# Prepare's small TensorE groups placed between the halves of the projection's sections, and the experts' outputs put back by a pure one-hot

## The chip, the cores and the metric

One core of one Trainium2 chip runs the whole program: one launch, one output. The metric is the device time in microseconds (us). Five engines work side by side, each on its own queue of instructions, served in order: TensorE (PE, with its weight loads as PEld), VectorE (DVE), ScalarE (ACT), GpSimd (POOL) and SyncE (SP), which here issues the large DMAs. They meet in semaphores: an instruction waits until a counter has reached a value.

## The reference

Two layers of a transformer with two streams, 256 latent rows and 256 context rows of 1024 features (512 rows, four tiles of 128). All arithmetic is float32.

```
for i in range(2):                                   # layers
    mod = silu(c) @ mod_w[i] + mod_b[i]              # six vectors for each stream: shift, scale, gate, twice
    h = rmsnorm(x) * (1 + scale) + shift
    p = h @ w_in[i]                                  # 2608 columns: mLSTM q, k, v, output gate, 16 gates,
                                                     # GQA q, k, v, MLA latents cq (256), ckv (128), kr (32)
    mLSTM:  q, k = silu(conv3(q, k)); gates' log-sigmoid, cumulative sums and running maxima, both ways
    GQA:    q, k normed per head and rotated; 6 heads of 64 over 2 key heads
    MLA:    q = rmsnorm(cq) @ wuq, k, v = rmsnorm(ckv) @ wukv; normed, q and kr rotated; 4 heads
    x = x + gate_a * (concat(mLSTM, GQA, MLA) @ w_out[i])
    x = x + gate_f * ffn(modulate(rmsnorm(x)))       # layer 0: dense swiglu, width 3584
                                                     # layer 1: 8 experts of width 3584, 2 per row, latent rows only
```

An expert is swiglu(x, wg, wu, wd); its output counts for a row with the softmax weight of its logit among the row's two best.

## The kernel before

**Products.** TensorE computes a float32 product of the large matrices as three products of rounded operands: each weight tile from DRAM is split by ScalarE into a rounded part (`round_tile`, line 592, W..H) and by VectorE into the rest (`rest_tile`, line 597, W..L), and `three` (lines 818 to 820) adds H x H, L x H and H x L. Small products (transposes, attention, modulation, latents) are made in full float32 in one call.

**Weight tiles.** SyncE fills a ring of six slots of 1 MB in one fixed order; a slot's next load waits for what read the slot last. In the projection the halves of a section's weights (512 input features each) go through two pairs of split buffers, A and B; in the experts through three, W0 to W2.

**A layer.** Each engine's program calls, in order, `norm`, `project`, `prepare`, `heads`, `out_project`, `norm`, and the ffn or the experts.

- `project`: seven sections of w_in's columns, W_Q, W_K, then those of ROWS_OF_W (W_AVCQ, W_CKV, W_OG, W_GQA, W_MV), each in two halves over four banks, and the sections alternate between banks 0 to 3 and 4 to 7. ScalarE and VectorE copy the results out, split the next weights, and do between them what a section makes possible: convolutions, the gates' logarithms, the norms of latents and of GQA, and VectorE the rotation. In layer 1 W_Q is computed for the 256 latent rows only.
- `prepare`: TensorE transposes latents (L920) and gates (L926), computes four modulations of the quad of `quads_in_prepare` (L842: eight products of 32 columns over two ring tiles), transposes GQA's heads (L936), multiplies the latents (L942, L945), transposes the stabilisers (L950) and the modulation rows (L853), keeps its clock up with ten products of no use (`keep_warm`, L834), waits for `mla_ready`, and transposes MLA's queries and keys (L960). VectorE meanwhile scans the gates (L1816 to L1827) and norms and rotates MLA's heads.
- `heads`: 46 units in layer 0 and 28 in layer 1, each an attention or mLSTM block of scores, a transpose and values (L984 to L1016), pipelined over the engines. Modulations of the quads of `quads_in_heads` are spread among the units (`modulation_steps`), eight in layer 0 and four in layer 1, each a product (L842) and later its turning (L853). It starts with `keep_warm` (three products) and the decay rows (L975).
- `experts`: a loop over eight experts. A turn takes 42 weight tiles of 1 MB (`tiles`: gate, up, down), 12 products each. The rows of an expert are gathered by a one-hot product (`gather`, L1135), and the outputs of the turn before are put back by `scatter` (L1142) at the first two gate and up sections: SMT (the transposed one-hot with the rows' weights) times YROW, in full float32. `SM` is made by VectorE (`one_hot`), transposed by TensorE ("ST", L1210), and copied by ScalarE. VectorE adds the banks to ACC.

Of the kernel before, what the change touches and what calls it, by code (L numbers as in the profile page):

```python
# [67 lines left out]
ROWS_OF_W = (W_AVCQ, W_CKV, W_OG, W_GQA, W_MV)  # L68
# [106 lines left out]
def plan_banks():  # L175
# [8 lines left out]
    for L in range(DEPTH):  # L184
# [3 lines left out]
        for h in range(8):  # L188
            plan.add(("conv", L, h), (h + 4) % 8)
        for s in range(len(ROWS_OF_W)):  # L190
            for t in range(NT):
                plan.add(("proj", L, s, t), 4 * ((s + 1) % 2) + t)
        for g in range(3):
            plan.add(("mlaT", L, g), g)
        for g in range(4):
            plan.add(("gateT", L, g), 4 + g)
        for q in quads_in_prepare(L):
            for i in range(4):
                plan.add(("mod", L, q, i), (i + 3) % 4)
        for g in range(4):  # L200
            plan.add(("gqaT", L, g), g)
        for t in range(NT):
            plan.add(("mlaq", L, t), 2 * (t % 2))
            plan.add(("mlakv", L, t), 2 * (t % 2) + 1)
        plan.add(("stab", L), 7)
        for q in quads_in_prepare(L):
            plan.add(("modT", L, q, 3), 6)
        for g in range(8):
            plan.add(("mlaH", L, g), (g + 4) % 8)
# [77 lines left out]
def build(nc, a, consts, out):  # L287
# [5 lines left out]
    with ExitStack() as ctx:  # L293
# [65 lines left out]
        VM = view(hT, 0, NT, LH, 64)  # L359
        CT = view(hT, 1024, 3, TOK)  # L360
# [6 lines left out]
        QR = view(bigA, 0, NT, LH, LQK)  # L367
        KR = view(bigA, 1536, NT, LH, LQK)
        rows_f = view(bigA, 3072, 2, 512)
        rows_b = view(hT, 2560, 2, 512)  # L370
        MT = view(bigB, 0, 8, TOK)
        KSQ = view(bigB, 0, NT, LH, 64)
# [6 lines left out]
        YROW = view(bigB, 3072, D)  # L379
        GM = view(bigA, 0, 2, P)  # L380
        SM = view(bigA, 256, 2, P)
        SMT = view(bigA, 512, 2, P)
# [9 lines left out]

        HH, HL = over("HH", "hT", 0, [P, KT, TOK]), over("HL", "bigB", 0, [P, KT, TOK])
        TH, TL = over("TH", "mix", 12288, [P, NT, 512]), over("TL", "spare", 0, [P, NT, 512])
        pairs = {"A": (over("WAH", "spare", 0, [P, SLOT]), over("WAL", "mix", 11456, [P, SLOT])),
# [6 lines left out]
        crow = view(spare, 0, 2, 512)  # L402
# [22 lines left out]
        MX, IDXF = tiny(8), tiny(4)  # L425
# [54 lines left out]
        loads, freed, splits = [], [], []  # L480
        used = [0]
# [4 lines left out]
        def load(src, nk, n, last, pair=None):  # L486

            if last is None:
                used[0] += 1
            free = ("product", last) if last else ("used", used[0])  # L490
            if pair is None:
                freed.append(free)
            else:
                splits.append((len(loads), pair, free))
                freed.append(("split", len(splits)))
            loads.append((len(loads) % RING, src, nk, n))
# [10 lines left out]
        for L in range(DEPTH):  # L507
            starts["in", L] = len(splits)
            for s, (c0, n) in enumerate((W_Q, W_K) + ROWS_OF_W):
                last = ("conv", L, 4 * s + 3) if s < 2 else ("proj", L, s - 2, NT - 1)  # L510
                for half in range(2):
                    load(kn(a["w_in"][L], 4 * half, 4, c0, n), 4, n, last if half else None, "AB"[half])
            for q in quads_in_prepare(L):
                load_modulation(L, q)
            load(kn(a["l_wuq"][L], 0, 2, 0, LH * LQK), 2, LH * LQK, ("mlaq", L, NT - 1))
            load(kn(a["l_wukv"][L], 0, 1, 0, 512), 1, 512, ("mlakv", L, NT - 1))
# [23 lines left out]
        first_slot = N0 % RING  # L540
# [75 lines left out]
        def ffn_split(eng, j, i):  # L616

            slot = (ffn_from + i) % RING
# [80 lines left out]
        def _(sp):  # L699
            def fill(n):  # L700
                slot, src, nk, w = loads[n]
                if n >= RING:
                    is_free(sp, freed[n - RING])
                sp.dma_start(slot_ap(slot, nk, w), src).then_inc(slot_full[slot], 16)

# [3 lines left out]
            with sp.Fori(1, NJ) as j:  # L709
                for i in range(6):  # L710
                    slot = (ffn_from + i) % RING
# [13 lines left out]
            def experts(p):  # L725
                for i in range(RING):
                    if p:
                        sp.wait_ge(split_lo, tile_no(0, NE - 1, PER - RING + i) + 1)
                    else:
                        is_free(sp, freed[N0 - RING + i])  # L730
# [22 lines left out]
        def _(pool):  # L753
# [13 lines left out]
            with nc.allow_non_contiguous_dma("small parameters"):  # L767
# [8 lines left out]
                pool.dma_start(RT[:, :, :], a["moe_router"][0].rearrange("(k p) e -> p k e", p=P)).then_inc(sem("params_loaded"), 16)  # L776
                pool.wait_ge(sem("mla_ready0"), 1)
# [6 lines left out]
                pool.memset(YACC[:, :, :], 0.0).then_inc(sem("sums_cleared"), 1)  # L784
                for n, u in enumerate([u for u in mixer_units(1) if u[0] == "M"]):
                    diagonal(1, u, n)
# [6 lines left out]
        def _(pe):  # L793
# [85 lines left out]
            def project(L):  # L879
                for c in range(2):  # L880
                    banks = [product(("conv", L, 4 * c + h)) for h in range(4)]
                    for half in range(2):
                        w = split_tile()
                        if c == 0:
                            pe.wait_ge(sem(f"features_{L}a"), 4 * half + 4)
                        for h, (o, full) in enumerate(banks):
                            for k in range(4):

                                cols = slice(h * MD, (h + 1) * MD)
                                toks = slice(conv_from(L, 4 * c), TOK)  # L890
                                x, y = (w[0][:, k, cols], w[1][:, k, cols]), features(4 * half + k, toks)
                                mm = three(o[0:MD, toks], x, y, half + k == 0, half + k == 4)
                            if half:
                                mm.then_inc(full, 1)
                        if not half:
                            mm.then_inc(tile_used, 1)
                for s, w in enumerate(ROWS_OF_W):
                    rows_product([("proj", L, s, t) for t in range(NT)], range(NT), [columns_for(L, w, t) for t in range(NT)])

            def rows_product(names, ts, columns):  # L900

                banks = [product(name) for name in names]
                for half in range(2):
                    w = split_tile()
                    for t, (o, full), cols in zip(ts, banks, columns):
                        for k in range(4):
                            mm = three(o[:, cols], features(4 * half + k, slice(t * P, (t + 1) * P)),
                                       (w[0][:, k, cols], w[1][:, k, cols]), half + k == 0, half + k == 4)
                        if half:
                            mm.then_inc(full, 1)  # L910
                    if not half:
                        mm.then_inc(tile_used, 1)

            def prepare(L):
                pe.wait_ge(sem(f"latent_ready{L}"), 1)
                for g in range(3):
# [4 lines left out]
                    mm.then_inc(full, 1)  # L921
                pe.wait_ge(sem(f"gates_ready{L}"), 1)
# [5 lines left out]
                for q in quads_in_prepare(L):  # L928
                    for i in range(4):
                        modulation(L, q, i)  # L930
# [1255 lines left out]
```

## Time and profile before

| | |
|---|---|
| three timed runs, median (lowest to highest) | 2290.88 us (2289.88 to 2293.57) |
| the profiled execution, its time | 2289.95 us |
| its span, first to last instruction | 2288.2 us |
| mean granted clock of TensorE | 0.967 of full |
| layer 0: projection, Prepare, heads | 46 to 179, to 229, to 366 us |
| layer 0: ffn | 435 to 912 us |
| layer 1: projection, Prepare, heads | 933 to 1049, to 1099, to 1195 us |
| experts, eight turns | 1262 to 2272 us |

Times in rows count from the first instruction. A granted clock of 1.00 is TensorE's 2.4 GHz, 0.50 its 1.2 GHz; a mean between them is a mixture. A busy time of matmuls is modelled: they overlap, so the distance from start to start is the safer price.

### The profile page before, as it was taken

Reading aid. Unit: us, or ns where it says so; the run is one execution under the profiler, and the core shown is the slowest. Engines: PE = TensorE matmul, PEld = TensorE weight load, DVE = VectorE, ACT = ScalarE, POOL = GpSimd, SP = SyncE. Lnnn points to the kernel's source line nnn. Section 1 sums busy time; section 2 is a strip of 40 time slices with the busy share of each in tenths; the row PEclk is TensorE's granted clock in tenths of the full one; section 3 lists DMA queues with packets and bytes.
Section 4 is the critical chain, followed back from the end, with each engine's and each line's share of the span. In section 5 each row is a group of like instructions: output and inputs, shape, how many; then the busy total and the mean of one; then the engine's idle time right before and its main releaser. Section 6 shows DMA issues by size and latency. Waiting matters only on the chain.

```text
span 2288.2 us, 28378 instructions
## 1 busy us (share of the span) xinstructions
PE 2197.9 (96%) x10529; PEld 1744.5 (76%) x10529; DVE 1463.0 (64%) x1659; ACT 1213.1 (53%) x1256; POOL 35.6 (2%) x81
## 2 busy tenths in 40 slices
PE   6999998899999999999997999999999999999997
PEld 3795666688888888796566887878888888878786
DVE  2346455633333343637355788888888988889886
ACT  3252555323222322443353777777777777777774
POOL 1000110000000000000000000000000000000000
PEclk7999899999999999999798999999999999999999
DMA  8234333222223221144133799999999999999994
GB/s 303 86 125 159 111 114 108 93 92 92 92 100 102 92 78 41 59 138 177 37 111 111 280 369 331 362 333 356 344 355 348 350 359 338 369 330 366 328 360 158
DMA packets 246723, 483.63 MB, mean 211 GB/s; under 512 B 7895, under 2 KB 21005, under 8 KB 246653
## 3 DMA queue, kind: packets, MB, share of 16 engines
q1 hardware_dynamic: 245056, 478.84, 59.2%
q10 hardware_dynamic: 972, 2.33, 0.3%
q0 software_dynamic: 624, 1.56, 0.3%
q8 instruction: 41, 0.67, 0.1%
q14 instruction: 30, 0.24, 0.0%
HBM read 481.64 MB, written 1.05 MB: 211 GB/s over the span
## 4 chain that ended last, share of the span: by engine, by line
PE 89%; DVE 5%; ACT 3%; issue 2%; DMA 1%; SPq 0%; POOL 0%; DVEq 0%; ACTq 0%; POOLq 0%
PE bank L818 24%; PE bank L820 24%; PE bank L819 24%; PE bank L1016 3%; PE bank L842 2%; PE bank L999 2%; PE bank L987 1%; DMA ring<-in_mod_w 1%; PE bank L834 1%; PE bank L1142 1%; PE bank L853 1%; PE bank L1170 1%; PE bank L989 1%; PE bank L1135 1%; PE bank L984 1%
## 5 line engine op out<-in xcount | busy, mean ns | idle before, releaser
L597 DVE TENSOR_TENSOR W2L<-ring,W2H 128x2048 fp32r<-128x2048 f32 x126 | 288.6, 2290 | 119.7 <-ACT W2H L592 119.7
L597 DVE TENSOR_TENSOR W0L<-ring,W0H 128x2048 fp32r<-128x2048 f32 x126 | 288.8, 2292 | 111.4 <-ACT W0H L592 111.4
L597 DVE TENSOR_TENSOR W1L<-ring,W1H 128x2048 fp32r<-128x2048 f32 x126 | 288.5, 2289 | 95.2 <-ACT W1H L592 95.2
L592 ACT ACTIVATE W2H<-ring 128x2048 fp32r<-128x2048 f32 x126 | 241.7, 1918 | 160.3 <-PE bank L820 154.0
L592 ACT ACTIVATE W1H<-ring 128x2048 fp32r<-128x2048 f32 x126 | 241.7, 1919 | 121.5 <-PE bank L820 121.5
L592 ACT ACTIVATE W0H<-ring 128x2048 fp32r<-128x2048 f32 x126 | 241.7, 1918 | 52.1 <-PE bank L820 52.0
L818 PE MATMUL bank<-W1H,TH 128*128 128x512 f32 x560 | 222.3, 397 | 7.4 <-DVE TL L2086 7.4
L818 PE MATMUL bank<-W2H,TH 128*128 128x512 f32 x560 | 225.1, 402 | 0.0
L820 PE MATMUL bank<-W2H,TL 128*128 128x512 f32 x560 | 218.3, 390 | 0.0
L820 PE MATMUL bank<-W1H,TL 128*128 128x512 f32 x560 | 218.2, 390 | 0.0
L819 PE MATMUL bank<-W2L,TH 128*128 128x512 f32 x560 | 218.2, 390 | 0.0
L819 PE MATMUL bank<-W1L,TH 128*128 128x512 f32 x560 | 218.1, 390 | 0.0
L818 PE MATMUL bank<-W0H,TH 128*128 128x512 f32 x448 | 179.1, 400 | 0.4 <-DVE TL L2064 0.4
L820 PE MATMUL bank<-W0H,TL 128*128 128x512 f32 x448 | 174.9, 390 | 0.0
L819 PE MATMUL bank<-W0L,TH 128*128 128x512 f32 x448 | 174.2, 389 | 0.0
L818 PEld LDWEIGHTS bank<-W1H,TH 128*128 128x128 f32 x560 | 105.1, 188 | 32.5 <-DVE W2L L597 8.9
L819 PEld LDWEIGHTS bank<-W2L,TH 128*128 128x128 f32 x560 | 105.2, 188 | 25.1 <-issue 3.8
L818 PEld LDWEIGHTS bank<-W2H,TH 128*128 128x128 f32 x560 | 105.2, 188 | 25.1 <-issue 3.9
L819 PEld LDWEIGHTS bank<-W1L,TH 128*128 128x128 f32 x560 | 105.2, 188 | 22.7 <-issue 1.4
L820 PEld LDWEIGHTS bank<-W2H,TL 128*128 128x128 f32 x560 | 105.1, 188 | 22.0
L820 PEld LDWEIGHTS bank<-W1H,TL 128*128 128x128 f32 x560 | 105.1, 188 | 22.0
L820 PEld LDWEIGHTS bank<-W0H,TL 128*128 128x128 f32 x448 | 84.1, 188 | 18.2
(331 smaller groups left out, 3959.4 us busy)
## 6 DMA issues: line engine op xcount, KB each, us to landing
ring<-in_moe_wg SPq DMA_DIRECT2D x112, 1024.0 KB, 6.5
ring<-in_moe_wu SPq DMA_DIRECT2D x112, 1024.0 KB, 6.8
ring<-in_moe_wd SPq DMA_DIRECT2D x112, 1024.0 KB, 6.8
ring<-in_mod_w SPq DMA_DIRECT2D x48, 1024.0 KB, 7.1
ring<-in_ffn_wg SPq DMA_DIRECT2D x14, 1024.0 KB, 5.0
ring<-in_ffn_wu SPq DMA_DIRECT2D x14, 1024.0 KB, 5.0
ring<-in_ffn_wd SPq DMA_DIRECT2D x14, 1024.0 KB, 5.0
ring<-in_w_in SPq DMA_DIRECT2D x16, 768.0 KB, 4.4
```

Source lines behind the costliest of these rows:

```text
L592: act.activation(hi, raw, ACT.Copy).then_inc(split_hi, 1)
L597: dve.tensor_tensor(lo, raw, hi.bitcast(F32), ALU.subtract).then_inc(split_lo, 1)
L818: pe.matmul(o, x[0], w[0], start=start, stop=False)
L819: pe.matmul(o, x[0], w[1], start=False, stop=False)
L820: return pe.matmul(o, x[1], w[0], start=False, stop=stop)
L834: pe.matmul(o[:, 0:n], ident, cst[:, 0:n], start=True, stop=True)
L842: mm = pe.matmul(o[32 * k:32 * k + 32, :], cwide[:, 4 * half + k, :], w[:, k, :], start=half == 0, stop=half == 1)
L853: mm = pe.matmul(o[:, at:at + 2], rows[:, i, k * P:(k + 1) * P], cst[:, C_QUADS:C_EARLY], start=True, stop=True)
L984: mm = pe.matmul(to, QK[0:MD, h, rows], QK[0:MD, 4 + h, 0:nk], start=True, stop=True)
L987: mm = pe.matmul(to, GT[p, h % 3, rows], GT[p, 3, 0:nk], start=True, stop=True)
L999: mm = pe.transpose(o[:, b * P:(b + 1) * P], PA[:, i % 2, b * P:(b + 1) * P], ident)
L1016: mm = pe.matmul(o[:, x * n:(x + 1) * n], PT[i % 2][:, at:at + P], v, start=b == 0, stop=b == nb - 1)
```

## The change

1. `prepare` is gone as a stage. The sections now come in the order W_CKV, W_AVCQ, W_GQA, W_OG, W_Q, W_K, W_MV, and between the two halves of a section TensorE does one small group: in GQA the latent transposes, in OG the products of the latents, in Q the transposes of the gates, in K those of GQA, in MV those of the stabilisers. MLA's transposes follow MV. A section's results and the group inside it use different four banks.
2. ScalarE's and VectorE's `project` are written out as one list each, with the weight splits (`split(n)`) between the steps of the old `prepare`. ScalarE takes the copies of MLA's keys and values from VectorE and copies the gates out of the banks; GpSimd copies the rotated keys.
3. The projection's weights use two ring slots; the other four hold WAL, the latents' transposes and weights, MLA's queries and keys, and the rows of the gates. The latents' weights are loaded behind the first section's.
4. The quad of modulation that stood in `prepare` goes to `quads_in_heads`; the ten clock-keeping products go, and those ahead of the heads become one.
5. The experts' outputs are weighted when they are copied out (YH by ScalarE, the rest YL by VectorE), and `scatter` is two products of rounded operands with a one-hot of zeros and ones. SM is gone: "ST" transposes GM, and two products of one column give each slot its weight (WSLOT).

```diff
-ROWS_OF_W = (W_AVCQ, W_CKV, W_OG, W_GQA, W_MV)
+ROWS_OF_W = (W_CKV, W_AVCQ, W_GQA, W_OG, W_MV)
+SECTIONS = (W_CKV, W_AVCQ, W_GQA, W_OG, W_Q, W_K, W_MV)
+LOW_BANKS = (W_AVCQ, W_OG, W_K)
 def quads_in_prepare(layer):
-    return [1]
+    return []
 def quads_in_heads(layer):
-    return [(0, 2), (1, 0)] if layer == 0 else [(1, 2)]
+    return [(0, 1), (0, 2), (1, 0)] if layer == 0 else [(1, 1), (1, 2)]
...
 # SyncE, behind a load n that is in aside (the second half of W_CKV)
+                    for k in range(2):
+                        sp.dma_start(prep[L].wq[k], a["l_wuq"][L, k * P:(k + 1) * P, :]).then_inc(sem(f"latent_weights{L}"), 16)
+                    sp.dma_start(prep[L].wkv, a["l_wukv"][L]).then_inc(sem(f"latent_weights{L}"), 16)
...
 # TensorE
             def project(L):
+                for w in SECTIONS:
+                    if w in (W_Q, W_K):
+                        c = 0 if w == W_Q else 1
+                        banks = [product(("conv", L, 4 * c + h)) for h in range(4)]
+                        conv_half(L, c, banks, 0)
+                        (turn_gates if w == W_Q else turn_gqa)(L)
+                        conv_half(L, c, banks, 1)
+                        continue
+                    s = ROWS_OF_W.index(w)
+                    banks, columns = [product(("proj", L, s, t)) for t in range(NT)], [columns_for(L, w, t) for t in range(NT)]
+                    if w == W_CKV:
+                        pe.wait_ge(sem(f"features_{L}a"), 4)
+                    rows_half(banks, range(NT), columns, 0)
+                    if w == W_CKV:
+                        pe.wait_ge(sem(f"features_{L}a"), 8)
+                    if w == W_GQA:
+                        turn_latents(L)
+                    if w == W_OG:
+                        from_latents(L)
+                    if w == W_MV:
+                        turn_stabilisers(L)
+                    rows_half(banks, range(NT), columns, 1)
+                turn_mla(L)
...
-                keep_warm(("mlaH", L, 0), 10)
...
             def heads(L):
-                keep_warm(("C", L, 0, 0), 3)
+                keep_warm(("C", L, 0, 0), 1)
...
                 def scatter(i, b, n):
-                    pe.matmul(o[:, :], SMT[:, t, :], YROW[:, 512 * c:512 * (c + 1)], start=True, stop=True).then_inc(full, 1)
+                    pe.matmul(o[:, :], SMT[:, t, :], YH[:, 512 * c:512 * (c + 1)], start=True, stop=False)
+                    pe.matmul(o[:, :], SMT[:, t, :], YL[:, 512 * c:512 * (c + 1)], start=False, stop=True).then_inc(full, 1)
...
                             for t in range(2):
-                                mm = pe.transpose(o[:, t * P:(t + 1) * P], SM[:, t, :], ident)
+                                pe.transpose(o[:, t * P:(t + 1) * P], GM[:, t, :], ident)
+                            for t in range(2):
+                                mm = pe.matmul(o[:, 2 * P:2 * P + 1], GM[:, t, :], WTOK[:, t, :], start=t == 0, stop=t == 1)
...
 # VectorE, project, from the output gates on
+                split(8)
+                rows_out(W_OG)
+                gates(L)
+                split(9)
+                rope(lambda t: PG[:, t, :].rearrange("p (h d) -> p h d", d=AD), AD, C_COSA, C_SINA, 8,
+                     lambda i: SQ[:, i, :].rearrange("p (h d) -> p h d", d=AD))
+                then(dve.tensor_copy(den[:, 0:1], grs[:, 16:17]))
+                dve.tensor_copy(den[:, 1:2], grs[:, 16:17]).then_inc(sem(f"gqa_ready{L}"), 1)
+                stabiliser_rows(L, 0)
+                split(10)
+                mla_means(L)
+                outer_taps(0)
+                split(11)
+                rstd(L, "mla", grs[:, 0:48])
...
+                stabiliser_rows(L, 1)
+                split(12)
...
+                outer_taps(1)
+                split(13)
...
 # VectorE, experts
-                dve.memset(YROW[:, :], 0.0)
-                dve.memset(SMT[:, :, :], 0.0).then_inc(sem("moe_cleared"), 1)
+                dve.memset(YH[:, :].bitcast(F32), 0.0)
+                dve.memset(YL[:, :].bitcast(F32), 0.0)
+                dve.memset(SMT[:, :, :].bitcast(F32), 0.0).then_inc(sem("moe_cleared"), 1)
...
+                        if (m, j) == ("d", NJ - 1):
+                            b, n = moe_at(p, e, "Y", c)
+                            dve.wait_ge(sem("rows_rounded"), e * 2 + (p * NE * 2 + c + 1))
+                            cols = slice(512 * c, 512 * (c + 1))
+                            dve.scalar_tensor_tensor(out=YL[:, cols], in0=bank[b][:, :], scalar=WSLOT[:, :],
+                                                     in1=YH[:, cols].bitcast(F32), op0=ALU.mult, op1=ALU.subtract).then_inc(bank_free[b], 1)
```

## Rows read from the trace of the kernel before

**Rows 1.** The page: busy share of each engine; one of the costliest groups (mean ns).
```profile
PE 2197.9 (96%) x10529; PEld 1744.5 (76%) x10529; DVE 1463.0 (64%) x1659; ACT 1213.1 (53%) x1256; POOL 35.6 (2%) x81
...
L592 ACT ACTIVATE W1H<-ring 128x2048 fp32r<-128x2048 f32 x126 | 241.7, 1919 | 121.5 <-PE bank L820 121.5
```

**Rows 2.** Windows of both layers: width, busy us of each engine, PEclk, DMA share, GB/s.
```profile
46.00:179.20 133.20, 132.07 (x687) 113.46 (x686) 68.04 (x115) 52.27 (x62) 0.00 (x0) 0.98 0.31 101
179.20:226.00 46.80, 42.70 (x234) 24.94 (x232) 30.44 (x78) 15.51 (x27) 0.00 (x0) 0.89 0.54 194
226.00:366.00 140.00, 134.12 (x798) 88.81 (x796) 73.75 (x256) 72.93 (x184) 13.60 (x40) 0.91 0.34 121
1049.20:1096.00 46.80, 42.85 (x234) 24.93 (x232) 29.56 (x76) 15.40 (x27) 0.00 (x0) 0.89 0.54 194
1096.00:1195.00 99.00, 94.69 (x485) 58.78 (x484) 45.96 (x142) 47.27 (x104) 6.79 (x20) 0.84 0.24 86
```

**Rows 3.** The chain of waits, Prepare and heads of layer 0: start, us, what.
```profile
183.16 1.90 PE bank L842 x16
185.48 7.52 DMA ring<-in_mod_w
...
194.98 3.61 PE bank L936 x16
...
208.62 3.66 PE bank L853 x32
212.28 10.39 PE bank L834 x20
222.67 3.50 PE bank L960 x32
226.16 2.58 PE bank L834 x6
...
239.44 3.57 PE bank L842 x16
...
257.85 1.85 PE bank L842 x16
```

**Rows 4.** Windows, one turn of the experts' loop.
```profile
1366.68:1492.80 126.12, 125.20 (x576) 102.67 (x575) 108.93 (x69) 94.03 (x69) 0.00 (x0) 1.00 0.97 350
```

**Rows 5.** Timelines of TensorE (W_Q, layer 1) and VectorE (layer 1): start, us.
```profile
933.30 0.33 PE L818 MATMUL bank<-HH,WAH 128*96 128x256 f32 x1 [0.63 <-DVE HL L1678]
...
945.41 0.39 PE L818 MATMUL bank<-HH,WAH 128*96 128x512 f32 x1
...
1014.97 0.22 DVE L1739 TENSOR_TENSOR mix<-mix,gains 128x64 f32<-128x64 f32 x1
...
1017.33 0.26 DVE L1749 SCALAR_TENSOR_TENSOR mix<-mix 128x16 f32<-128x16 f32 x2 [1.84 <-ACT mix L1398]
...
1045.09 0.90 DVE L1727 TENSOR_TENSOR scr<-mix,cst 128x128 f32<-128x128 f32 x4
...
1049.13 0.69 DVE L1732 TENSOR_TENSOR mix<-mix,scr 128x512 f32<-128x512 f32 x1
...
1051.48 1.21 DVE L1816 TENSOR_TENSOR_SCAN bigA<-cst,bank 4x512 f32<-4x512 f32 x1 [0.35 <-PE bank L926]
...
1055.89 0.68 DVE L1827 TENSOR_TENSOR bigA<-bigA 4x512 f32<-4x512 f32 x1
```

**Rows 6.** Timelines of three engines at the start of a turn of the experts' loop.
```profile
1391.70 1.28 ACT L592 ACT_TABLE_LOAD   x1 [0.39 <-PE bank L820]
...
1398.65 2.29 DVE L597 TENSOR_TENSOR W1L<-ring,W1H 128x2048 fp32r<-128x2048 f32 x1 [0.82 <-ACT W1H L592]
...
1393.92 0.39 PE L820 MATMUL bank<-W1H,TL 128*128 128x512 f32 x1
1394.15 1.02 PE L1142 MATMUL bank<-bigB,bigA 128*128 128x512 f32 x2
...
1395.24 0.40 PE L819 MATMUL bank<-W2L,TH 128*128 128x512 f32 x1
```

More of the change, by code:

```diff
@@ L879, in project @@
             def project(L):
[L880 to L896, printed above, removed]
@@ new lines, in project, with conv_half @@
+                turn_mla(L)
+            def conv_half(L, c, banks, half):
+                w = split_tile()
+                for h, (o, full) in enumerate(banks):
+                    for k in range(4):
+                        cols = slice(h * MD, (h + 1) * MD)
+                        toks = slice(conv_from(L, 4 * c), TOK)
+                        x, y = (w[0][:, k, cols], w[1][:, k, cols]), features(4 * half + k, toks)
+                        mm = three(o[0:MD, toks], x, y, half + k == 0, half + k == 4)
+                    if half:
+                        mm.then_inc(full, 1)
+                if not half:
+                    mm.then_inc(tile_used, 1)
@@ new lines, in rows_half @@
+            def rows_half(banks, ts, columns, half):
+                w = split_tile()
+                for t, (o, full), cols in zip(ts, banks, columns):
+                    for k in range(4):
+                        mm = three(o[:, cols], features(4 * half + k, slice(t * P, (t + 1) * P)),
+                                   (w[0][:, k, cols], w[1][:, k, cols]), half + k == 0, half + k == 4)
+                    if half:
+                        mm.then_inc(full, 1)
+                if not half:
+                    mm.then_inc(tile_used, 1)
@@ L903, in rows_product, with turn_latents @@
                 for half in range(2):
[L904 to L914, printed above, removed]
+                    rows_half(banks, ts, columns, half)
+            def turn_latents(L):
                 pe.wait_ge(sem(f"latent_ready{L}"), 1)
@@ new lines, in project @@
+                then(ins)
+                stabiliser_rows(L, 1)
+                split(12)
+                for t in range(NT):
+                    ins = dve.tensor_tensor(here.QR[:, t], here.QR[:, t], gains[:, L, G_LQ:G_LQ + LQK].unsqueeze(1).broadcast_to([P, LH, LQK]), ALU.mult)
+                then(ins)
+                outer_taps(1)
+                split(13)
+                rope(lambda t: here.QR[:, t, :, 64:96], ROPE, C_COSL, C_SINL, LH,
+                     lambda i: SQ[:, i, 0:128].rearrange("p (h d) -> p h d", h=LH))
@@ new lines, in project @@
+                dve.tensor_copy(den[:, 0:1], grs[:, 0:1]).then_inc(sem(f"mla_ready{L}"), 1)
+                dve.wait_ge(sem(f"out_gate{L}"), 1)
+                gate = PMO[:, query_tiles(L)[0]:NT, 0:MW]
+                dve.tensor_tensor(gate, gate, gains[:, L, G_M:G_M + MW].unsqueeze(1).broadcast_to([P, len(query_tiles(L)), MW]), ALU.mult)\
+                    .then_inc(sem(f"gate_scaled{L}"), 1)
+                rows_out(W_MV)
+                for g in range(1, 8, 2):
+                    o, free = take_out(dve, ("mlaH", L, g))
+                    dve.tensor_copy(MT[0:LQK, g, :], o[0:LQK, :]).then_inc(free, 1)
```

505 lines of the change are left out of this document (266 added, 239 removed).

## The prediction

> **What bounds the kernel now.** I read the page first: TensorE is busy for 96% of the span, VectorE for 64%, ScalarE for 53% [rows 1]. A busy share is a mean over stages, so I then read the stages by windows [rows 2]: the projection (46 to 179 us in layer 0) runs TensorE without a gap at a granted clock of 0.98, while VectorE works 68 of 133 us and ScalarE 52. Prepare, behind it, takes 46.8 us in each layer; the reader is to see that its clock is 0.89 and VectorE idle for a third of it. The heads (226 to 366 and 1096 to 1195 us) are TensorE's again, 134 of 140 us busy, at 0.91 and 0.84. The chain of waits then says what Prepare's time is made of [rows 3]: a DMA of modulation weights of 7.52 us, 10.39 us of products that only keep the clock up (L834), and groups that depend on VectorE. Last, one turn of the experts' loop [rows 4]: TensorE is busy 125.2 of 126.1 us at full clock, but the DMA engines are too, at 0.97 of their time.
>
> **Prepare taken apart.** From the end of the projection (179.2) to the first decay row (226.16 + 2.58 = 228.7) are 49.5 us. I go through what leaves that path.
> - Ten clock-keeping products, 10.39 us, and two of the three ahead of the heads, 2/3 of 2.58 = 1.7 us [rows 3]. Both go.
> - Four modulations run from 183.16 to 194.98, 11.8 us, with a DMA wait inside [rows 3]. In the heads one takes 1.85 us, so four are 7.4: 4.4 us of waiting go. The 7.4 us and the turning of the four rows, 3.66 us, are not saved: they move into the heads, where TensorE is the bound, and cost the same there.
> - The 16 transposes of L936 take 3.61 us, the 32 of L960 take 3.50 [rows 3]: half the clock after the DMA wait. Between full-clock products they should take 1.8, so 1.8 us go.
> - VectorE's late last copy of the projection's values (0.6 us, the difference of 183.16 - 179.2 = 4.0 to 28 transposes at 0.11 = 3.1, rounded down) goes.
> Sum: 10.4 + 1.7 + 4.4 + 1.8 + 0.6 = 18.9 us a layer. What stays on the path: the latent transposes, 8.6 us of latent matrices, gates, GQA and stabilisers now stand between the halves of the sections, at the same price as before, and the MLA transposes (3.50 us) still follow the last section, since nothing of the projection is left behind them.
>
> **Whether the halves cover the groups.** Each group now waits for what VectorE and ScalarE make of an earlier section, and both queues are served in order: a late step holds the weight split behind it, and that holds TensorE. I walked both queues through both layers with the durations of the trace. In layer 0 every split is there before its half begins; the nearest is the first half of K, some 4 us early. In layer 1 Q is projected for 256 columns only, and its section takes 945.41 - 933.30 = 12.1 us [rows 5], stalls of about one us in it, instead of some 22. With 16 gate transposes at 0.11 us (1.75) TensorE wants K some 13.2 to 13.9 us after the last output-gate product. VectorE has to do, one after the other: the last copy and the gates, 0.6 + (1017.33 + 0.26 - 1014.97) = 3.2; wait for ScalarE's rounding of the second half of Q, 1.92 x 1536/2048 = 1.4 [rows 1], and take the rest, 2.29 x 1536/2048 = 1.7 [rows 6]; the GQA rotation, 1045.09 to 1049.82, 4.7; its two flags, 0.4; the forward stabilisers, 1051.48 to 1056.57, 5.1 [rows 5]; the rest of K, 1.7. Together 18.2 us: TensorE waits 4.3 to 5.0 us; I take 4.5, and 2 for a half clock behind it, as after the DMA wait of Prepare (1.8 above). Layer 1 then gains 18.9 - 6.5 = 12.4 us. What is late next there is the backward stabilisers; they are wanted a section later, and K (22 us) covers them.
>
> **Start of layer 0.** The first split shrinks from 1536 to 640 columns and stands ahead of the features on ScalarE and VectorE: 896/2048 x (1.92 + 2.29) = 1.8 us earlier. In layer 1 the features wait for transposes, so nothing is gained there. Layer 0: 18.9 + 1.8 = 20.7 us.
>
> **Queues that are passed.** The projection's loads now share two ring slots. A section's half is fetched when the same half of the section before is split. The slowest DMA of the chain, 7.52 us for the rest of a megabyte [rows 3], is more than any of these tiles of 0.75 MB or less should need, and at least 10 us of products lie between a split and the use of the next tile in its slot: covered; without cover some 7 us a time. On SyncE's queue the modulation loads of the heads now stand behind the last projection product, because the first takes the slot of that product's weights. The MLA transposes (3.5 us) and what lies between the first decay row and the first modulation (239.44 - 228.7 = 10.7, less a unit as it comes one earlier) stand before their use, 11 to 14 us against the 7.52 of the same row: covered, some 7 us a layer if not. GpSimd gets four small copies of keys a layer, ready a hundred us before they are wanted: nothing.
>
> **The experts.** In front of a scatter one product starts 0.23 us after the other (1393.92, 1394.15); behind it the next but one starts at 1395.24 [rows 6]. So one scatter in full fp32 costs 1395.24 - 1394.15 - 0.23 = 0.87 us. Two products with rounded operands cost 2 x 0.23 = 0.45: 0.41 us saved, four times a turn, 1.65 us. Against it stand two products of one column, for the weight of each slot: the nearest row are those of two columns, 32 pieces in 3.66 us, four pieces: 0.46 us. But the first two scatters stand behind the loop's start, where ScalarE loads two tables. Its chain from 1391.70 ends in VectorE's rest at 1398.65 + 2.29 = 1400.94. TensorE wanted that tile two dozen products and a scatter later, at 1395.24 - 0.23 + 24 x 0.23 + 0.87 = 1401.4; with two shorter scatters at 1400.6, and some 0.1 us goes from VectorE's end to its start. So half of the first 0.82 us, and a little, turns into a wait: 0.5. A turn gains 1.65 - 0.5 - 0.46 = 0.69 us, eight turns 5.5. VectorE's new step per half of the output (0.7 us, as other two-input steps of 512 columns) waits for ScalarE's copy, and the next expert's split is queued behind it; VectorE is idle for 17 of 126 us in a turn [rows 4], most of it in waits for ScalarE ahead of a split, into which these steps fall; without that cover they would cost their 1.4 us a turn. One more clearing of 1024 columns before the loop costs about 1.1 (half of 2.29): 4.4 us net. At the end the new step and the shorter scatters cancel. Bounds: zero, and 8 x (1.65 - 0.46) = 9.5.
>
> **Sum.** 20.7 + 12.4 + 4.4 = 37.5 us. The profiled execution took 2289.95 us around a span of 2288.2; its time is 0.93 below the median of the three runs (2290.88), so it is a fair base: 2289.95 - 37.5 = 2252 us.
>
> **Rivals.**
> - *The projection loses its clock* (the one on the other side). TensorE now changes banks and waits at six places a layer. The heads, a stretch of small groups with short waits, are at 0.91 and 0.84 though busy for 96% [rows 2]. If the new projection (146 us in layer 0, 132 in layer 1) fell from 0.98 to 0.91, it would lose 278 x 0.98/0.91 - 278 = 21 us: 2274. At 0.84 it loses 46: 2299, slower. It decides at 0.87. Against it: the projection's own changes of banks cost no clock before, the groups are 1 to 9 us of matrix work between 5 to 11 us of dense products, and in my walk they wait nowhere but before K.
>  The Trainium skill, TensorE: Matmul & The Clock Gate, section "A second HAM failure mode: psum-queue depth-cycling", says that an engine which idles briefly between groups of products, bank after bank, has its clock move between half and full. The heads here agree with it (0.84 in a stretch with 95.7% busy); the projection before does not show it. By that rule the change would end where the rival above does, at 2274 to 2299 us.
> - *VectorE's queue is later than I think.* It takes over 30 us a layer from Prepare into the projection [rows 2]. If both layers wait 5 us at K, and 5 more at the last section with 2 of clock each time, 37 shrinks by 4 x 7 - 6.5 to 16: 2274. For it speaks that each step hangs on two queues; against it, 98 us of work in 146.
> - *Modulations in the heads run at half clock.* Of the heads' modulations one took 3.57 us and one 1.85 [rows 3]. If all eight that move do the former, 8 x 1.7 = 14 us go: 2266.
> - *The experts are bound by DMA* (0.97 busy [rows 4]): the 4.4 us vanish, 2257. Against it: in the same loop the load queue waits for VectorE to free a slot, and ScalarE for TensorE, not for data.
> - *More than forecast*: no stall in layer 1 (6.5), all of the scatters' 9.5 us, and modulations that fill the 6 us in which the heads now wait: 2252 - 6.5 - (9.5 - 1.1 - 4.4) - 6 = 2236.
>
> **Chances.** The forecast within 10 us (DMA-bound experts in it) 0.56; more than that 0.08; VectorE late 0.14; half-clock modulations 0.09; the clock of the projection 0.13, of which a third lies between 2270 and 2280, a sixth within the bound of no change, the rest above. 0.2% of the time is 4.6 us, about what a measurement of this kernel can tell from no change. Faster 0.89, same 0.03, slower 0.08. The range takes in the two ends worked out above but the clock's: 2236 to 2277.
>
> **What would show it.** In the changed profile: no L834 run of ten, the four modulations of each Prepare among the heads' units; from the end of the features to the first decay row some 147 us in layer 0 and 138 in layer 1; one wait of TensorE of 4 to 5 us in layer 1 before the first half of K, on VectorE's rest, and none like it in layer 0; heads longer by 11 us a layer; an expert's turn 0.7 us shorter, with a new short wait for VectorE at the second section. Wrong would be: waits of TensorE at several groups, a projection below 0.95 of clock, a first modulation that waits for its DMA, or a turn that stays at 126.1.

## The result, and the profile after

The changed kernel takes 2274.57 us (median of four runs, 2271.32 to 2276.65), the kernel before 2290.38 beside it: a ratio of 0.993 [0.991, 0.995] (in brackets, here and below, the 95% interval of the ratio to the kernel before, run beside it). It is faster, by 16 us where 38 were forecast. The profiled execution is one of 2276.65 us with a span of 2274.8 and a mean granted clock of 0.958; before it was 0.967. Further runs of the same kernel (experiment 5) gave 2270.1 us, from 2252.43 to 2274.82.

The busy shares of the page say nothing of it; this line answers to the first of [rows 1]:
```profile
PE 2188.2 (96%) x10513; PEld 1758.0 (77%) x10513; DVE 1463.7 (64%) x1646; ACT 1224.4 (54%) x1290; POOL 37.6 (2%) x89
```
The stages do. Windows of TensorE, cut at the first product of each projection, the first decay row and the end of the heads of both layers, and the experts; columns: window, width, busy us, PEclk, DMA share, GB/s. The kernel before:
```profile
50.79:228.67 177.88, 173.78 (x910) 0.97 0.35 119
228.67:368.86 140.19, 133.86 (x809) 0.91 0.34 121
...
933.30:1098.55 165.25, 160.77 (x911) 0.96 0.38 128
1098.55:1196.13 97.58, 93.27 (x489) 0.84 0.25 87
...
1262.46:2288.15 1025.69, 1005.62 (x4600) 1.00 0.94 336
```
The changed kernel, cut at the same places:
```profile
49.45:208.08 158.63, 158.38 (x790) 0.93 0.21 67
208.08:356.31 148.23, 143.22 (x905) 0.94 0.58 205
...
923.06:1077.37 154.31, 148.83 (x791) 0.89 0.21 69
1077.37:1191.16 113.79, 109.32 (x585) 0.82 0.54 193
...
1258.06:2274.85 1016.79, 996.39 (x4633) 1.00 0.95 339
```
The five widths change by -19.3, +8.0, -10.9, +16.2 and -8.9 us, -14.8 in all. The reader should also multiply each width by its clock, which gives roughly the time that the stage would take at full clock (roughly, as waits do not scale and the clock is given to two digits): -25.0, +11.8, -21.3, +11.3, -8.9, together -32.1. So most of the work that the forecast saw go did go (by this estimate), and some 17 us came back as a lower clock. In layer 0's projection TensorE is busy for 158.38 of 158.63 us, and the clock is nevertheless 0.93.

Where it is lost is seen in short windows at the start of both projections:
```profile
50.00:55.00 5.00, 5.00 (x25) 0.50 0.00 0
...
65.00:70.00 5.00, 5.00 (x26) 0.50 0.52 198
70.00:75.00 5.00, 5.00 (x22) 0.70 0.09 9
75.00:80.00 5.00, 5.00 (x31) 1.00 0.55 201
...
920.00:923.00 3.00, 1.31 (x8) 0.98 0.31 116
923.00:926.00 3.00, 2.94 (x14) 0.50 0.02 5
...
938.00:945.00 7.00, 7.00 (x33) 0.50 0.44 149
```
and in the timeline of TensorE, layer 0, at the first product of each half of the first section (160 columns), of the second (384) and of the third:
```profile
49.45 0.47 PE L856 MATMUL bank<-WAH,HH 128*128 128x160 f32 x1 [0.27 <-DVE HL L1757]
...
59.76 0.41 PE L856 MATMUL bank<-WBH,HH 128*128 128x160 f32 x1
...
70.00 0.60 PE L856 MATMUL bank<-WAH,HH 128*128 128x384 f32 x1
...
88.08 0.39 PE L856 MATMUL bank<-WAH,HH 128*128 128x512 f32 x1
```
The same section in the kernel before, where it stood behind a 384-column one (the third row begins the section after it):
```profile
112.58 0.23 PE L818 MATMUL bank<-WAH,HH 128*128 128x160 f32 x1
...
117.90 0.27 PE L818 MATMUL bank<-WBH,HH 128*128 128x160 f32 x1
...
123.26 0.38 PE L818 MATMUL bank<-WAH,HH 128*128 128x400 f32 x1
```
A half took 5.3 us before and takes 10.3 now. The change has made W_CKV, the narrowest section, the first one. It starts at 1.2 GHz, runs there from end to end without a gap, and only the 384-column products behind it bring 2.4 GHz back. From 49.45 to 88.08 the two sections take 38.6 us.

The wait at K and the experts' turn show as forecast. Behind the first product, the projections hold one wait of TensorE of more than 0.3 us, in layer 1 (engine, line, releaser, total, times, longest):
```profile
PE bank L856 <- DVE WAL L619: 5.2, 1, 5.2
```
and a turn of the experts' loop, 126.12 us in [rows 4], takes
```profile
1386.65:1512.12 125.47, 124.29 (x580) 102.94 (x579) 109.79 (x70) 94.27 (x71) 0.00 (x0) 1.00 0.98 351
```

### The profile page after: what moved, and what is told of

Read it like the earlier page. It is cut to its first block, busy times and chain, and to the rows that moved or that the text cites. A ratio compares the mean times of both kernels' runs of the same rounds, so it can differ in the third digit from the quotient of the medians.

```text
span 2274.8 us, 28468 instructions
## 1 busy us (share of the span) xinstructions
PE 2188.2 (96%) x10513; PEld 1758.0 (77%) x10513; DVE 1463.7 (64%) x1646; ACT 1224.4 (54%) x1290; POOL 37.6 (2%) x89
## 4 chain that ended last, share of the span: by engine, by line
PE 87%; DVE 5%; ACT 4%; issue 2%; DMA 1%; SPq 0%; ACTq 0%; DVEq 0%
PE bank L856 24%; PE bank L858 23%; PE bank L857 23%; PE bank L1083 3%; PE bank L880 2%; PE bank L1066 2%; PE bank L1054 2%; ACT W1H L614 1%; PE bank L891 1%; DVE W1L L619 1%; PE bank L1202 1%; PE bank L1238 1%; PE bank L1056 1%; PE bank L1051 1%; DMA ring<-in_mod_w 1%
## 5 line engine op out<-in xcount | busy, mean ns | idle before, releaser
L856 PE MATMUL bank<-W2H,TH 128*128 128x512 f32 x560 | 218.5, 390 | 0.0
```

The lines of the kernel that those rows point to most:

```text
L856: pe.matmul(o, x[0], w[0], start=start, stop=False)
```

## The experiments

**1. The wide section first.** W_AVCQ (384 columns) and W_CKV (160) change places, with their banks, splits, copies, the wait for features and the loads of the latents' weights behind the first of them.
```diff
-SECTIONS = (W_CKV, W_AVCQ, W_GQA, W_OG, W_Q, W_K, W_MV)
-LOW_BANKS = (W_AVCQ, W_OG, W_K)
+SECTIONS = (W_AVCQ, W_CKV, W_GQA, W_OG, W_Q, W_K, W_MV)
+LOW_BANKS = (W_CKV, W_OG, W_K)
...
-                    if w == W_CKV:
+                    if w == W_AVCQ:
                         pe.wait_ge(sem(f"features_{L}a"), 4)
```


> The 384-column section (latent queries and the keys of attention) is projected first, the 160-column one second; all else as in the changed kernel. Theory A (a stream of 160-column products entered behind the features' waits leaves TensorE at 1.2 GHz; wide products bring it to 2.4 GHz as W_Q did in the kernel before): the first windows of 5 us in layer 0 go from 0.50 four times over to about 0.55, 0.8, 1.0; the two sections together take some 30 us instead of 38.7, the narrow one 5.3 us a half; 7 to 10 us a layer, 2255 to 2261 us in all. Theory B (the start is at half clock for some 20 us whatever the width): the wide section takes up to 16.7 us a half, and the time stays at 2272 to 2277.

Measured: 2249.4 us (2240.46 to 2264.18), 0.982 [0.978, 0.985] of the kernel before. The profiled execution is the one of 2261.51 us. Its windows at the start of layer 0:
```profile
50.00:55.00 5.00, 5.00 (x25) 0.83 0.00 0
55.00:60.00 5.00, 5.00 (x30) 1.00 0.25 66
...
70.00:75.00 5.00, 5.00 (x47) 1.00 0.66 210
```
The two sections take 49.91 to 78.15, 28.2 us instead of 38.6, and the narrow one 5.3 us a half. The projection of layer 0 takes 148.27 us instead of 158.63, at 0.99. Theory A in layer 0; the median is 6 us below its range. The order of the six groups, their banks' changes and their waits are the same in both kernels, so these did not cost the clock there. Layer 1's projection takes 143.44 us instead of 154.31, but in this profile its first product already ran at 2.4 GHz, which happens without the edit too (experiment 5: 143.62), so that gain is not shown to be the edit's. Layer 1's heads, which the edit does not touch, take 120.20 us at 0.76 here.

**2. A warm start.** The order of the change stays; products that only keep the clock up are put ahead.
```diff
                     if w == W_CKV:
+                        keep_warm(("proj", L, 0, 0), 12, 256)
                         pe.wait_ge(sem(f"features_{L}a"), 4)
```


> The order of the changed kernel, with 12 products of 256 columns on the identity, results unused, ahead of the first section's wait for features in both layers. Theory A: they cost some 4 to 6 us a layer (less what lies in the wait for features), and the narrow section behind them runs at 2.4 GHz, 5.3 us a half instead of 10.3: a net gain of 5 to 7 us a layer, 2260 to 2265 us. Theory B (the narrow section falls to 1.2 GHz on its own, however it is entered): the clock falls back within it and the time is 8 to 12 us longer than the changed kernel's, 2282 to 2287.

Measured: 2254.31 us (2248.43 to 2267.69), 0.984 [0.981, 0.987]. Windows of layer 0, before and in the narrow section:
```profile
45.00:50.00 5.00, 4.59 (x22) 0.66 0.53 157
50.00:55.00 5.00, 5.00 (x29) 1.00 0.00 0
55.00:60.00 5.00, 5.00 (x47) 1.00 0.52 161
```
The first section begins at 53.89, 4.4 us later, and the two sections take 27.6 us, so they end 6.6 us sooner than in the changed kernel (81.45 instead of 88.08). Entered at 2.4 GHz behind 5 us of dense products, the narrow ones stay there. Theory A in layer 0; the median is 6 us below its range. Layer 1's projection takes 143.24 us and its heads 113.80 at 0.82.

**3. VectorE's order at K.**
```diff
-                stabiliser_rows(L, 0)
                 split(10)
+                stabiliser_rows(L, 0)
```


> VectorE takes the rest of the first half of K ahead of the forward stabilisers, in both layers. Theory A (the one wait of layer 1 is VectorE's order): the wait of 5.2 us goes to under 1 us, the first half of K is at full clock, and the span falls by 5 to 7 us: 2267.5 to 2270. Theory B (VectorE's queue as a whole is late): the wait turns up again at the second half of K or at the section of the memory values, 3 us or more, and the time stays within 2 us of the changed kernel's.

Measured: 2247.88 us (2239.74 to 2258.14), 0.981 [0.978, 0.983]. The wait at the first half of K is gone, and the one that takes its place, in the same layer at the second half, is short:
```profile
PE bank L856 <- DVE WBL L619: 0.5, 1, 0.5
```
So theory A holds for the wait, but the median fell by far more than 5 to 7 us. In this profile layer 1's projection starts at 2.4 GHz (137.63 us at 0.98), though nothing ahead of it was edited. The edit's own share is told by layer 1's projection where it starts at 2.4 GHz with and without the edit: 143.62 (experiment 5) to 137.63 us, 6.0, and 143.44 to 137.67 us, 5.8, in experiments 1 and 6.

**4. The narrow section doubled.** The columns ahead of it are fetched, split and multiplied with it and not copied out.
```diff
-W_Q, W_K, W_OG, W_GQA, W_AVCQ, W_CKV, W_MV = (0, 384), (384, 384), (1152, 400), (1552, 512), (2064, 384), (2448, 160), (768, 384)
+W_Q, W_K, W_OG, W_GQA, W_AVCQ, W_CKV, W_MV = (0, 384), (384, 384), (1152, 400), (1552, 512), (2064, 384), (2288, 320), (768, 384)
...
+                            src = slice(160, 320) if w == W_CKV else cols
+                            cols = slice(0, 160) if w == W_CKV else cols
-                            dve.tensor_copy(PROJ[w][:, t, cols], o[:, cols]).then_inc(free, 1)
+                            dve.tensor_copy(PROJ[w][:, t, cols], o[:, src]).then_inc(free, 1)
```


> The first section keeps its place but is fetched, split and multiplied with 320 columns instead of 160; only the last 160 are copied out, so the work of that section is doubled and the result the same. Theory A (the width of the products sets whether the clock rises): the clock reaches 1.0 within 10 us of the start, a half takes about 7 to 9 us, less than the 10.3 of the narrow one though it multiplies twice as much; 2 to 6 us a layer are gained, 2262 to 2271 us. Theory B (the clock is low for some 20 us anyway): a half takes 14 us, and the time grows by 7 us a layer, to some 2288.

Measured: 2267.5 us (2249.95 to 2270.61), 0.990 [0.989, 0.992]. Windows:
```profile
50.00:55.00 5.00, 5.00 (x23) 0.61 0.00 0
55.00:60.00 5.00, 5.00 (x36) 1.00 0.50 157
```
This profile is the fastest of the five runs, and its layer 1 started at 2.4 GHz too, so only layer 0 tells. There the first section now takes 49.79 to 65.81, 16.0 us, with twice the products' columns, where the narrow one took 20.5. In the same place, the wider products were followed by 2.4 GHz and the narrow ones were not. The median lies only 3 us below that of the unedited kernel in the next experiment; theory A rests on these windows.

**5. The changed kernel again.**

> The changed kernel unedited, beside the other kernels of this call. In its profile both layers start the projection at 1.2 GHz; in the run with VectorE's order changed, layer 1 started at 2.4 GHz though nothing ahead of it was edited. Theory A (the narrow first section starts cold every time): all runs at 2269 to 2278 us, mean granted clock 0.957 to 0.963. Theory B (in layer 1 it comes and goes): some runs near 2258 to 2264 us at a mean clock of 0.965 or more.

Measured: 2270.1 us (2252.43 to 2274.82), 0.990 [0.988, 0.993]. The profiled execution is the one of 2252.43. Its windows at the start of layer 1's projection (which begins at 923.47), then that projection and its heads:
```profile
916.00:921.00 5.00, 4.50 (x24) 0.66 0.51 155
921.00:926.00 5.00, 3.84 (x32) 1.00 0.02 7
926.00:931.00 5.00, 5.00 (x48) 1.00 0.25 60
...
923.47:1067.09 143.62, 138.16 (x790) 0.95 0.24 74
1067.09:1166.88 99.79, 95.32 (x585) 0.93 0.61 220
```
Here the clock fell among the norm transposes and was back before the narrow section, which then ran at 2.4 GHz. In the first profile it fell just as that section began. The projection is 10.7 us shorter for it. The heads are 14.0 us shorter as well (99.79), but the start does not decide that: layer 1's projection starts at 2.4 GHz in experiments 1 and 2 too, and there the same heads take 120.20 and 113.80 us. Layer 0 starts at 1.2 GHz as before (158.77 us). Theory B, in two of six runs by their mean clock (0.969; the others 0.960 to 0.964).

**6. Experiments 1 and 3 together.**

> The wide section first, and VectorE's rest of K ahead of the stabilisers. Theory A (two separate losses): they add up. In the profiles the first edit took some 10 us out of the projection of each layer, the second 6.4 out of layer 1: 2274.6 - 20.6 - 6.4 = 2248 us, 2236 to 2256 with what the heads' clock adds or takes; projection of layer 1, first product to first decay row, about 137 us. Theory B (taking one wait away lets another come up, or the heads fall to the lower clock in exchange): no faster than either edit alone, 2250 us or more.

Measured: 2241.49 us (2240.94 to 2243.45), 0.979 [0.978, 0.980]. Theory A: the losses are separate. Layer 1's projection and heads:
```profile
912.85:1050.52 137.67, 136.71 (x790) 0.98 0.24 73
1050.52:1156.03 105.51, 102.09 (x585) 0.87 0.59 208
```

**7. The experts' part alone,** on the kernel before (clearing, one-hot, weights and scatters as in the diff of the change).

> The kernel before with only the experts' part of the change (one-hot without the weight, weighting in the two rounded halves of the output, two products per scatter). Theory A (the trace of the changed kernel: a turn 0.68 us shorter, eight times, a tail 3.0 shorter, a clearing 0.8 longer): 7.6 us, 2283 us (2281 to 2285). Theory B (my forecast, without the tail): 4.4 us, 2286 us. Theory C (the turn is bound by DMA and got shorter only with what stands ahead of it): no difference.

Measured: 2284.7 us (2282.5 to 2288.95) against 2289.21, 0.998 [0.997, 0.999]: 4.5 us. Taken from 2289.21, theory B's 4.4 us give 2284.8, theory A's 7.6 give 2281.6, which is outside the interval. Theory B by this difference (2284.7 also lies in the range stated for theory A, which counted from a kernel before of 2290.4). The stretch behind the last turn got shorter only in the whole change: there VectorE's gap ahead of its last four steps is 3.14 us before, 2.75 in this kernel and 0.47 in the changed one. Why is open.

**8. The heads' wait filled,** on top of experiment 6. Shortly after the first scores TensorE waits for ScalarE's copy of a decay row: 2.4 us in both layers of the changed kernel, 2.1 in both of the kernel before, 2.4 and 1.4 in layers 0 and 1 of experiment 6.
```diff
                     for d in range(2):
+                        if h == 1 and d == 1:
+                            keep_warm(("S", L, units[1]), 5)
                         o, full = product(("C", L, h, d))
```


> As the kernel with both edits, and five products of 512 columns on the identity, results unused, at the wait of 2.4 us for ScalarE's copy of a decay row, shortly after the start of the heads, in both layers. Theory A (that wait is what sends the heads to the lower clock): the heads' first 40 us run at 2.4 GHz in both layers, the granted clock of layer 1's heads rises from 0.76 to 0.87 to 0.9 or more, and the time falls by 4 to 12 us against the kernel with both edits, with a smaller spread. Theory B (the heads' small groups lose the clock by themselves, further on): no gain, within 3 us of it.

Measured: 2232.7 us (2229.11 to 2238.09), 0.975 [0.974, 0.977]: the best kernel of the study with experiment 11, 8.8 us below experiment 6 in the median. The longest wait left in layer 1's heads, and the heads as a whole:
```profile
PE bank L1044 <- ACT spare L1528: 2.1, 3, 0.7
```
```profile
1051.65:1148.26 96.61, 94.55 (x595) 1.00 0.64 229
```
105.5 us at 0.87 have become 96.6 at 1.00, with the five products in them. The gain is theory A's, but its reason is not shown. In the profile of experiment 6, without the five products, the clock of layer 1's heads fell between 1052 and 1053 us, ahead of the wait of 1.36 us that ends at 1056.09:
```profile
1050.00:1052.00 2.00, 1.31 (x4) 1.00 1.05 396
1052.00:1053.00 1.00, 1.00 (x3) 0.68 1.07 408
1053.00:1058.00 5.00, 3.64 (x6) 0.50 1.05 387
```
```profile
1056.09 0.79 PE L1042 MATMUL bank<-CS,SELECT 36*128 36x512 f32 x1 [1.36 <-ACT spare L1526]
```
Layer 0's heads hardly moved (149.54 to 149.34 us): their first 10 us went from 0.67 to 1.00, and the clock fell later. The spread did not shrink.

**9. The same five products on the changed kernel alone.**

> The changed kernel with only the five products of 512 columns at the start of the heads' wait for ScalarE's copy of a decay row, in both layers; its narrow first section and its wait at K stay. Theory A (the heads' lost clock is a loss of its own, beside those of the projection): the granted clock of layer 1's heads is 0.95 or more, their length 97 to 101 us instead of 113.8, and the median falls by 5 to 12 us from 2270, with layer 0's start still at 1.2 GHz for 20 us. Theory B (the gain came only with the other two edits): heads at 0.82 to 0.93 as before, no gain.

Measured: 2255.83 us (2249.92 to 2260.93), 0.984 [0.982, 0.986], 14 us below the median of the unedited kernel (experiment 5), which was not run beside it and has two runs of six as low. Layer 1's heads:
```profile
1063.57:1169.87 106.30, 104.24 (x595) 0.90 0.59 207
```
A gain, but not the one that theory A described: layer 1's projection happened to start at 2.4 GHz in this profile, and its heads lost the clock nevertheless. At their start it fell as the five products began, and was back 3.5 us later, while they ran:
```profile
1066.00:1067.00 1.00, 1.00 (x3) 0.83 1.05 391
1067.00:1070.00 3.00, 3.00 (x4) 0.50 1.05 388
1070.00:1075.00 5.00, 5.00 (x19) 0.99 1.05 387
```
It fell twice more between 1090 and 1130 us. Part of the gain may therefore be the start of layer 1.

**10. The gap ahead of layer 1.**
```diff
-                    keep_warm(("norm", L, w, 0), {"0f": 6, "1a": 15, "1f": 4}[f"{L}{w}"])
+                    keep_warm(("norm", L, w, 0), {"0f": 6, "1a": 20, "1f": 4}[f"{L}{w}"])
```


> The changed kernel with 20 instead of 15 clock-keeping products ahead of layer 1's norm transposes, where TensorE otherwise waits 2.3 us for the first normalised rows; layer 0 is not touched. Theory A (that gap, with the half idle transposes behind it, is what lets the clock fall just ahead of the narrow section): layer 1's first section is at 2.4 GHz in the profile, its projection 143 to 144 us, and no run is above 2262 us. Theory B (the half idle 4 us of transposes are enough for it): layer 1 still starts at 1.2 GHz in some runs, and the times spread from 2252 to 2276 us as the unedited kernel's do.

Measured: 2250.43 us (2249.44 to 2266.74), 0.983 [0.981, 0.984]. The wait of 2.3 us is gone, and still, in the profiled execution (2266.74 us):
```profile
919.00:924.00 5.00, 3.19 (x25) 0.99 0.02 5
922.35:923.85 1.50, 1.50 (x14) 1.00 0.04 11
923.85:941.50 17.65, 17.65 (x85) 0.50 0.32 104
```
The narrow section begins at 922.35, behind the transposes with their short waits, and its first 14 products still run at 2.4 GHz; then the clock falls, with TensorE busy all the time, and stays down to the section's end. So the narrow products do not keep the clock by themselves: behind the dense products of experiment 2 they did, behind the transposes here they did not. That is theory B; the other four runs, 2249.44 to 2257.05 us, are more like experiment 5's run with a warm start. What decides in which execution it happens stays open.

**11. All edits.**

> All edits together: the wide section first, the rest of K ahead of the stabilisers, the heads' wait filled, and 20 clock-keeping products ahead of layer 1's norm transposes. Theory A (with the wide section first layer 1's start costs little, whatever the clock does at the gap): within 4 us of the kernel without the last edit, 2229 to 2237 us. Theory B (the fall at the gap still costs some 3 us at half clock): 2 to 5 us faster, 2227 to 2231 us.

Measured: 2234.59 us (2230.76 to 2245.73), 0.976 [0.974, 0.978], not to be told from experiment 8. With the wide section first the gap ahead of layer 1 costs nothing that these runs resolve.

## Why the prediction was wrong, step by step

- **The failed step** is the price of the sections in the new order. The prediction carried all sections over at the durations that the trace of before showed, and asked only whether the groups between their halves would make TensorE wait. The sum has no term for the clock at which a section starts in its new place; it was put at nothing, without a reason. W_CKV had those durations at 2.4 GHz, behind a section that had raised the clock. At the head of the projection it costs 20.5 instead of 10.7 us, and the start of the next section 1.4 more. Experiment 1 puts that at 10.4 us in layer 0, the two profiles of the unedited kernel at 10.7 in layer 1, where it comes and goes. Half of it could be read in the trace of the kernel before: layer 0's projection is entered at 1.2 GHz. These are windows just ahead of layer 0's projection, of its first 4.2 us and behind them, when the clock rose under W_Q:
```profile
45.00:50.80 5.80, 4.13 (x17) 0.55 0.87 303
50.80:55.00 4.20, 4.20 (x15) 0.81 0.01 3
55.00:60.00 5.00, 5.00 (x23) 1.00 0.23 66
```
  That start cost some 0.8 us (4.2 us at 0.81). That 160-column products would leave the clock where it was for 20 us, no row before showed.
- **The work was right.** By the prediction's terms layer 0's projection should shrink from 177.9 by 18.9 and the 11.1 that move, to 147.9 us; with the wide section first it takes 148.1 to 149.2. Layer 1's should come to 165.25 - 12.4 - 11.1 = 141.8 (the 138 among the signs to look for did not follow from the sum); it takes 143.2 to 143.6 where the start is at 2.4 GHz and the wait at K stands.
- **The wait at K**, 4.3 to 5.0 us, is 5.2, and none stands in layer 0. With the half clock behind it 6.5 us were forecast; the edit that removes it is worth 5.8 to 6.0.
- **The heads.** 11 us more a layer were forecast, and at full clock it is 11.8 and 11.3 (width times clock, as above). At the clock granted it is 8.0 and 16.2. Layer 1's heads are at 0.82 in one execution and 0.93 in another; experiment 1, which leaves them as they are, has them at 0.76. What decides it stays open.
- **The experts.** 4.4 us forecast, 4.5 measured by themselves; a turn is shorter by 0.65 us, 0.69 forecast. In the changed kernel's windows the stage is 8.9 us shorter, of which eight turns make 5.2. Of the rest, 3 us lie behind the last turn, most of them VectorE's gap of experiment 7; I did not test them.
- **The sum.** The profiled execution is 24.7 us above 2252: the two starts 21.1, layer 1's heads 5.2, the stretch between heads and FFN of layer 0 2.9 (62.80 to 65.70), other terms of the projections and of layer 0's start 2.6, less 3.0 for layer 0's heads and 3.9 for the experts. That makes 24.9; the dense FFN is 0.6 shorter, and the rest is rounding.
- **Luck.** Two of ten executions of the changed kernel, 2252.43 and 2252.59 us, meet the forecast of 2252. In the first, which was profiled, the terms do not agree one by one: layer 0's projection is 10.9 us above its terms (158.77), and layer 1's heads 8.9 below theirs (99.79 instead of 97.58 + 11.1), as their clock was 0.93 and not 0.84.
- **The rivals.** The one in which the projection loses its clock names the time almost to the microsecond: 2274 at 0.91, and the two projections come to a mean of 0.91. The loss was in the projections' clock, as it said, but its reason fell, so it met the time by luck. It blamed the changes of banks and waits at six places; experiment 1 keeps them all and has 0.99 in layer 0, experiment 6 has 1.00 and 0.98. The rule of the Trainium skill, TensorE: Matmul & The Clock Gate, section "A second HAM failure mode: psum-queue depth-cycling", therefore does not explain the loss in this projection. In experiments 8 and 11 layer 1's heads go through all their banks at 1.00, so the changes of banks alone did not cost the clock there; what costs it in the other profiles of the heads is not shown. VectorE's late queue gave the time 2274 as well, but there is only the one wait; modulations at half clock occur in layer 1 as part of its heads' clock (three of eight take 3.64 us, four 1.92); DMA did not bind the experts, as they got faster.

## What to carry to other kernels

A section's duration belongs to the clock at which it was measured: before moving one to a place behind a gap or behind sparse transposes, look at the granted clock there, and at whether the section that used to stand there was the one that raised it. Try wide products first after a wait and narrow ones behind them (here 28.2 instead of 38.6 us for two sections). Multiply width by granted clock, stage by stage, to tell work that was saved from clock that was lost.

## What was not expected of the hardware

- TensorE was recorded busy for 5.00 of 5.00 us in window after window and stayed at 1.2 GHz for 20 us, as long as the products had 160 columns; in the same place 320 columns brought 2.4 GHz within 10 us, 384 within 10 us. Entered at 2.4 GHz, the same 160-column stream kept it in experiments 2 and 5 and lost it after 1.5 us in experiment 10. The Trainium skill, TensorE: Matmul & The Clock Gate, section "What's actually happening", has the clock follow how busy TensorE has recently been; these windows do not agree with it if busy is taken in the profile's sense: 5.00 of 5.00 us, and 0.50 granted.
- The same kernel took 2252.43 and 2274.82 us in one set of runs, and 2276.65 in another. The profiled executions of 2252.43 and 2276.65 show the difference as clock in layer 1: 10.7 us in its projection, 14.0 in its heads. Without the five products of experiment 8, the same instructions of layer 1's heads took from 99.79 us (0.93) to 120.20 us (0.76) in eight profiles.
- Five products whose results nobody uses, put into a wait near the start of layer 1's heads, came with heads at 1.00 throughout in both profiles of experiments 8 and 11 (96.61 and 96.64 us), where experiment 6 took 105.51. It is not shown that the wait is what costs the clock: in experiment 6 the clock fell ahead of it, and in experiment 9, with the wait filled, it fell three times.
